# A two-layer mixer trunk: gate and pooling weights loaded in parts, and gate pieces spread over a whole attention head

### What is the reference?

```python
def stick_breaking_attention(q, k, v):          # per query block of 128
    z = jnp.einsum("bqhd,bkhd->bhqk", q[:, q0:kend], k[:, :kend]) * scale
    mask = s_idx < t_idx                        # strictly causal
    log_beta = jax.nn.log_sigmoid(z)
    log_1m = jnp.where(mask, jax.nn.log_sigmoid(-z), 0.0)
    log_stay = lax.cumsum(log_1m, axis=3, reverse=True) - log_1m
    wts = jnp.where(mask, jnp.exp(log_beta + log_stay), 0.0)
    outs.append(jnp.einsum("bhqk,bkhd->bqhd", wts, v[:, :kend]))
...
def even_mixer(h, w_in, pool_w, pool_scale, w_out):
    p = h @ w_in
    q, k, v, u, g = jnp.split(p, np.cumsum([SB_WIDTH, SB_WIDTH, SB_WIDTH, POOL_WIDTH]).tolist(), axis=-1)
    a = stick_breaking_attention(q.reshape(hs), k.reshape(hs), v.reshape(hs)).reshape(b, s_len, SB_WIDTH)
    po = multiscale_pool(u, pool_w, pool_scale)
    y = jnp.concatenate([a, po], axis=-1) * jax.nn.silu(g)
    return y @ w_out
...
def reference(x, ...):
    for layer in range(2):
        h = rms_norm(x, ln_pre)
        o = even_mixer(h, ...) if layer == 0 else odd_mixer(h, ...)
        x = x + rms_norm(o, ln_post)
```

### Which lines change?

The load of the last gate block (wg3) is issued in eight parts over the steps 2, 6, ... 30 of head 6, where it was one load at step 8. The loads of the pooling groups 3 and 0 and of the pooling weights (pw), issued together at step 8 of head 7, become nine loads at steps 2, 5, ... 26. The sixteen gate pieces of head 7 are spread over all of its 40 steps by the length of a step; before, the first eight steps had none. The space of group 0 moves by 4096 bytes and changes places with the gate pieces' scratch tiles (g3s); as it now reaches into the space of the post-norm weights, their load waits for the last projection of group 0.

```diff
--- before.py
+++ after.py
@@ -68,8 +68,6 @@
             tgt = cum[hs + 1] * n // cum[-1]
             if h == 0:
                 tgt = min(n, (cum[hs + 1] + 900 * min(hs + 1, LV) // LV) * n // (cum[-1] + 900))
-            if h == 7:
-                tgt = max(0, cum[hs + 1] - cum[LV]) * n // (cum[-1] - cum[LV])
             out.append(us[done:max(done, tgt)])
             done = max(done, tgt)
         assert done == n
@@ -318,9 +316,9 @@
         mst = place("mst", [128, 128], F32, 74816)
         zerw = msk[:, 511:512].broadcast_to([128, 512])
         wg3 = place("wg", [128, 16, 512], BF16, 41024)
-        g3s = [place("g3s", [128, 512], F32, 65600 + 2048 * j) for j in range(2)]
-
-        wu = {gi: place("wu", [128, 16, 256], BF16, o) for gi, o in ((3, 28736), (0, 57408), (2, 41024), (1, 49216))}
+        g3s = [place("g3s", [128, 512], F32, 57408 + 2048 * j) for j in range(2)]
+
+        wu = {gi: place("wu", [128, 16, 256], BF16, o) for gi, o in ((3, 28736), (0, 61504), (2, 41024), (1, 49216))}
         pw = place("pw", [128, 2048], BF16, 36928)
         bones = place("bones", [128, 128], F32, 79200)
         id32 = place("id32", [128, 32], F32, 79712)
@@ -499,7 +497,7 @@
                 kind, h, tg, part = u
                 if kind == "g3":
                     if u == ("g3", 0, 3, 3):
-                        T.wait_ge(wg3_in, 16)
+                        T.wait_ge(wg3_in, 8 * 16)
                     proj(u[:3], wg3, h * 128, R0, tg)
                     return
                 w, nth = wh[h % 2], 16 * (h // 2 + 1)
@@ -592,7 +590,7 @@
             late = None
             for pas, tg, gi in POOL_ORDER:
                 if tg == 3:
-                    T.wait_ge(wu_in[gi], 16)
+                    T.wait_ge(wu_in[gi], 64 if gi in (3, 0) else 16)
                 for cc in range(2):
                     proj(("u", gi, cc, tg), wu[gi], cc * 128, R0, tg)
                 if late:
@@ -1315,15 +1313,23 @@
                     if hs == 1:
                         behind_fill(("v", h, 3))
                     wh_load(h + 2, hs // 8)
-                if hs == LV and h == 6:
-                    behind_fill(("v", 6, 3))
-                    load(wg3[:], w0g[3], wg3_in)
-                if hs == LV and h == 7:
-                    behind_fill(("v", 7, 3))
-                    load(wu[3][:], w0u[3], wu_in[3])
-                    behind_fill(("z", 7 * STEPS_A_HEAD - 1))
-                    load(wu[0][:], w0u[0], wu_in[0])
-                    load(pw[:], pw_d, pw_in)
+                if h == 6 and hs % 4 == 2 and hs < 32:
+                    p = hs // 4
+                    if p == 0:
+                        behind_fill(("v", 6, 3))
+                    load(wg3[:, 2 * p:2 * p + 2, :], w0g[3][:, 2 * p:2 * p + 2, :], wg3_in)
+                if h == 7 and hs % 3 == 2 and hs < 27:
+                    p = hs // 3
+                    if p == 0:
+                        behind_fill(("v", 7, 3))
+                    if p < 4:
+                        load(wu[3][:, 4 * p:4 * p + 4, :], w0u[3][:, 4 * p:4 * p + 4, :], wu_in[3])
+                    elif p == 4:
+                        load(pw[:], pw_d, pw_in)
+                    else:
+                        if p == 5:
+                            G.wait_ge(av_done, 7 * STEPS_A_HEAD)
+                        load(wu[0][:, 4 * p - 20:4 * p - 16, :], w0u[0][:, 4 * p - 20:4 * p - 16, :], wu_in[0])
 
 
             behind_fill(("g3", 3, 0))
@@ -1491,6 +1497,8 @@
                 b, f, d = FL["g3", 3, tg]
                 Q.wait_ge(drained[b], d)
             Q.wait_ge(av_done, N_STEPS)
+            b, f, d = FL["u", 0, 1, 0]
+            Q.wait_ge(full[b], f)
             load(gpost[:], gb_d[1], gpost_in)
 
 
```

### What did one profiled run look like?

One profiled execution on the slowest core, in us unless ns is written; L12 is line 12 of the kernel. 1 busy time (PEld: TensorE's weight loads), 2 busy tenths in 40 slices (PEclk: granted clock), 3 DMA queues, 4 the chain that ended last, 5 costly groups with the idle time before them and its releaser, 6 DMA issues.

```text
span 2208.1 us, 36061 instructions; the slowest of 8 cores (2199.0 to 2208.1 us)
## 1 busy us (share of the span) xinstructions
PE 2150.5 (97%) x12716; PEld 1115.1 (51%) x12716; DVE 978.7 (44%) x1174; ACT 640.5 (29%) x1250; POOL 601.7 (27%) x638
## 2 busy tenths in 40 slices
PE   5999999999988899999999999999999999999998
PEld 3544566666655444444445555544444444444443
DVE  5500277777766578444433223256422222222222
ACT  4511255555544311333431222244100000012221
POOL 0000166666655301133222333410000000003333
PEclk9999999999999999999999999999999999999999
DMA  9441166566665317633433132363422222473444
GB/s 269 122 65 26 21 95 88 90 92 94 93 96 98 67 34 113 170 129 141 153 125 77 42 74 46 70 119 87 86 38 39 38 38 38 78 130 123 152 152 164
DMA packets 168832, 208.26 MB, mean 94 GB/s; under 512 B 128849, under 2 KB 139601, under 8 KB 154705
## 3 DMA queue, kind: packets, MB, share of 16 engines
q1 hardware_dynamic: 147394, 134.13, 22.9%
q0 software_dynamic: 21264, 71.83, 20.0%
HBM read 198.04 MB, written 33.55 MB: 105 GB/s over the span
## 4 chain that ended last, share of the span: by engine, by line
PE 94%; DMA 3%; DVE 1%; issue 0%; ACT 0%; POOL 0%; SPq 0%; DVEq 0%; POOLq 0%; ACTq 0%
PE ps L437 59%; PE ps L710 10%; PE ps L631 10%; PE ps L516 5%; PE ps L656 3%; PE ps L561 3%; PE ps L530 2%; DMA ATt<-At 1%; PE ps L449 1%; DMA wg<-w0g 1%; DVE Cr L1003 1%; PE ps L588 1%; PE ps L539 0%; DMA xt<-x 0%; DMA xq<-x 0%
## 5 line engine op out<-in xcount | busy, mean ns | idle before, releaser
L437 PE MATMUL ps<-R,w1s 128*128 128x512 bf16 x2048 | 442.2, 379 | 0.0
L1312 POOL TENSOR_TENSOR At<-Cr 128x512 bf16<-128x512 f32 (+3 forms) x320 | 289.2, 912 | 292.3 <-DVE Cr L1003 259.2
L437 PE MATMUL ps<-R,wg 128*128 128x512 bf16 x1536 | 338.7, 381 | 0.0
L437 PEld LDWEIGHTS ps<-R,w1s 128*128 128x128 bf16 x2048 | 200.4, 98 | 241.6
L437 PE MATMUL ps<-R,wh 128*128 128x512 bf16 x1024 | 253.2, 381 | 0.3 <-issue 0.2
L437 PEld LDWEIGHTS ps<-R,wg 128*128 128x128 bf16 x1536 | 149.9, 98 | 177.9 <-issue 4.0
L437 PE MATMUL ps<-R,w1c 128*128 128x512 bf16 x1024 | 224.5, 379 | 1.9 <-DVE tmp L1122 1.9
L1003 DVE TENSOR_TENSOR_SCAN Cr<-ps,Cr,msk 128x512 f32<-128x512 f32 (+2 forms) x192 | 207.9, 1083 | 29.4 <-ACT ps L785 11.0
L785 ACT ACTIVATE ps<-ps 128x512 f32<-128x512 f32 (+3 forms) x320 | 165.9, 521 | 166.8 <-PE ps L530 166.0
L1003 DVE TENSOR_TENSOR_SCAN Cr<-ps,msk 128x512 f32<-128x512 f32 (+3 forms) x128 | 142.8, 1118 | 115.5 <-ACT ps L785 99.7
L631 PE MATMUL ps<-R,R 128*128 128x512 bf16 x768 | 170.8, 379 | 0.0
(11 more groups left out here) (133 smaller groups left out, 2062.9 us busy)
## 6 DMA issues: line engine op xcount, KB each, us to landing
xr<-x SPq DMA_DIRECT2D x16, 1024.0 KB, 6.8
x1s<-xr SPq DMA_DIRECT2D x16, 1024.0 KB, 4.7
w1s<-w1s POOLq DMA_DIRECT2D x8, 2048.0 KB, 14.6
xr<-x1s SPq DMA_DIRECT2D x16, 1024.0 KB, 6.7
out<-xr SPq DMA_DIRECT2D x15, 1024.0 KB, 4.7
wh<-w0h POOLq DMA_DIRECT2D x32, 384.0 KB, 5.5
xt<-x SPq DMA_DIRECT2D x8, 1024.0 KB, 15.0
xq<-x SPq DMA_DIRECT2D x8, 1024.0 KB, 16.7
```

The source lines that it names most:

```text
L437: ins = T.matmul(banks[b], lhsT=w[:, dc, c0:c0 + 128], rhs=src[:, dc, tg * 512:(tg + 1) * 512], start=(dc == 0), stop=(dc == 15))
L1312: G.tensor_tensor(out=At[t % 5][:, 0:n], in0=C[:, 512 * c:512 * c + n], in1=C[:, 512 * c + 1:512 * c + 1 + n], op=SUB).then_inc(sub_done, 1)
```

### What were the times without the change?

| | before |
|---|---|
| time, median of 3 runs (lowest to highest) | 2212.87 us (2208.68 to 2615.28) |
| profiled execution: time / span of its slowest core | 2209.29 / 2208.1 us |
| PE busy | 2150.5 us, 97% |
| DVE, ACT, POOL busy | 44%, 29%, 27% |
| chain that ended last: PE, DMA, DVE | 94%, 3%, 1% |

### Faster or slower?

Change in run time: -0.35%.

The changed kernel takes 2205.22 us (median of 10 runs, lowest 2202.86), the kernel before 2213.01 us over its 10 runs; the ratio is 0.9965, with a 95% interval of 0.9956 to 0.9974. That is about 7.8 us between the medians, half of the 15.9 us of the forecast. Some runs of every kernel here, before and after alike, were disturbed and took 2216 to 2623 us; the ratios leave them out, and without them the two medians are 2211.5 and 2204.75 us, 6.8 us apart.

What follows compares the result with a forecast made beforehand. TensorE sets the time, with losses in three short holes; 5.7 + 1.6 + 4.9 + 3.7 = 15.9 us off a median of 2212.87 gives about 2197, predicted 2196 us, between 2187 and 2207.

Steps and rivals of the forecast that it cites:

- Head 6: Behind the last gate block's single 2048 KB load: eight parts close a 5.7 us TensorE hole; lower clock adds 1.6 us.
- Head 7: First eight steps of head 7: gate pieces from step 0 fill 4.9 us idle and recover 3.7 us of clock.
- this danger: Head 7: thinner filling hides transposes less, seventeen part loads each delay them 1 to 2 us; 2218 us.
- The clock terms: Lower granted clock costs 1.6 us at 0.90 in head 6 and 3.7 us at 0.82 at head 7's start.
- The hole at the end: At 760 us: TensorE's 7.8 us wait stays, as two pooling groups' loads still issue behind the last gate piece.

### Why was the prediction right in head 6 and wrong at the end of head 7?

The main cause of the outcome: the change does save what was looked for in heads 6 and 7, 13.2 us, but spreading the gate pieces makes the last of them end earlier, so that the loads of pooling groups 2 and 1, which wait for it, go out 0.2 us ahead of the last transpose of the attention weights and no longer 0.2 us behind it; TensorE's wait for that transpose grows from 7.5 to 14.6 us (medians of the eight cores). With those two loads issued 1.1 us later against the transpose, and nothing else changed, the kernel took 2190.56 us and the wait was 1.1 us. The measured 2205.22 us lies inside the range of 2187 to 2207 us, but the gain is half of the one that was added up.

**Head 6, right.** The prediction said that the 2048 KB load of the last gate block held up a transpose, that eight parts would not, and that 5.7 + 1.6 = 7.3 us were to be had. Head 6 became 7.0 us shorter, and the parts of head 6 put alone into the kernel before gave a ratio of 0.9959 (0.9940 to 0.9979), no less a gain than that of the whole change.

**Head 7, right in sign, the term too large and its cause incomplete.** It said that gate pieces from step 0 would fill an idle start: 4.9 us of idle time and 3.7 us of lost clock, 8.6 us. Head 7 became 6.2 us shorter. The start was filled (19.27 of 20 us busy, granted clock 1.00), but the rest of the head gained small waits, 2.5 us in all on every core (at most 0.7 before): TensorE turns a short step and then waits for ScalarE's copy of it. And the pieces alone do not do it: with the spread kept and the loads of head 7 whole again, head 7 took 83.0 us and a transpose of 17 us stood in the chain of waits; with the parts kept and the spread undone it took 83.4. The thick filling of the kernel before had hidden those transposes: beside its whole loads in head 7 they took up to 14.8 to 17.7 us on the eight cores, and TensorE waited for one at most 1.5 us. The prediction named this danger, but for part loads, which do not bring it about: beside them a transpose took up to 6.8 us, where the quickest took 2.4, and on no core did TensorE wait for one in heads 6 and 7 before the hole at the end.

**The clock terms, loosely worked out.** The sum charged the lower clock (1.6 and 3.7 us) to idle time as well; over the busy 10.33 and 15.61 us the terms are 1.0 and 2.8 us. It also left out that the granted clock was still 0.93 from 645 to 669.5 us, with TensorE busy throughout, which is another 1.7 us. The two errors nearly cancel and do not bear on the outcome.

**The hole at the end, the step that failed.** The prediction said of the 7.8 us hole at 760 us that "it stays", because the two loads are still issued behind the last gate piece. What it did not ask is when that piece would now end, beside the last transpose. Before, GpSimd waited 0.55 us for the piece, and that wait kept the loads behind the transpose; the spread took the wait away. The hole grew by 7.1 us, which takes back all that was won in head 7: the change without its spread took 2203.59 us, ratio 0.9969 (0.9957 to 0.9980), the change 0.9965 (0.9956 to 0.9974). So the measured gain is that of head 6, and head 7 and the hole cancel out. The sum by stages is -7.0 - 6.2 + 7.1 = -6.1 us, of the 7.8 us between the medians; no run pins down where the rest lies.

**How 0.4 us at the issue cost seven.** The profile books the transposes, which SyncE issues, on a hardware queue and the loads, which GpSimd issues, on a software queue, both against the same 16 DMA engines. The packet records of the trace show how they share them (first and last start, us):

| at the end of head 7 | last transpose: 512 packets of 256 bytes | its last packet of 4 bytes | packets of the two loads |
|---|---|---|---|
| before, load 0.2 us behind (core 7) | 761.28 to 762.18 | 768.69 | from 762.96 |
| after, load 0.2 us ahead (core 1) | 754.38 to 764.94 | 765.24 (its own or that of two small loads behind it) | 752.08 to 764.71 |
| load 0.9 us behind (core 3) | 747.68 to 748.52 | 748.64 | from 749.80 |

In the kernel after, the two queues start about as many packets as each other: in the five successive microseconds from 757.9 us the loads start 31, 35, 21, 28 and 25 packets (a few of 4 bytes among them) and the transpose 32, 34, 22, 28 and 25. A load's data packet carries 8192 bytes and a transpose packet 256, so the transpose crawls until the loads are done. The Trainium skill, page "DMA: Bandwidth & Descriptors", section "Queues, rings and completion order", says that each DMA engine goes round the queues that have work for it, a packet at a time. The counts just given, summed over the 16 engines, agree with that. Taking turns does not explain the late start, which stays open: the first packet of the transpose came 4.5 us after its issue (749.91 us), against 1.1 us in the two other rows, although from 750.60 to 752.08 us no packet of any queue was under way. In the kernel before, on this core, all 512 data packets had started before the first load packet did, and the cost was of another kind: the 4-byte packets at the end of the transpose, which we read as its landing signal, started only from 766.83 to 768.69 us, between load packets, and TensorE went on at 769.16. That these packets are the signal is our reading; that the hole is 1.1 us with the load 0.9 us behind was measured.

Taken by itself, the change is nearly what was forecast: with the two loads held behind the last transposes in both kernels, the kernel before took 2203.56 us (the mean of two runs, so without an interval) and the changed one 2190.20 us, 13.4 us apart where 15.9 were predicted.

### What carries over to other kernels?

When work is moved, ask of every DMA that waits for this work when it will now be issued, and beside which small transfers that a busy engine is waiting for: "still behind the same event" does not mean at the same place in the queue. A large load belongs behind the last latency-bound transfer by a wait on that transfer's landing, or in parts spread among the steps; here the wait took the hole from 14.6 to 1.1 us, and the parts made head 6 7.0 us shorter. And a stage that hides slow transfers under thick filling should not be thinned before the transfers are made short.

### What did the runs show that was not expected?

When the two loads were issued 0.4 us earlier against the last transpose, it took 15.64 us to land in place of 8.85; issued 0.7 us later than in the kernel before, 2.51. A transpose whose data packets had all started before the first load packet did still landed some 6 us late (8.85 against 2.51 us). And parts of 256 KB landed in 4.3 to 4.5 us while transposes were in flight, without a long wait of TensorE on either of the two heads in which they were issued.
